# The order of a top-k selection's ranks and masks, of key transposes, stores and branch projections in a one-layer hybrid decoder step

**Profile.** One profiled execution on the slowest core, in us unless ns is written; L12 is line 12 of the kernel. 1 busy time (PEld: TensorE's weight loads), 2 busy tenths in 40 slices (PEclk: granted clock), 3 DMA queues, 4 the chain that ended last, 5 costly groups with the idle time before them and its releaser, 6 DMA issues.

```text
span 495.3 us, 9725 instructions
## 1 busy us (share of the span) xinstructions
PE 447.4 (90%) x3800; PEld 414.8 (84%) x3800; DVE 344.5 (70%) x672; ACT 266.5 (54%) x543; POOL 98.0 (20%) x95
## 2 busy tenths in 40 slices
PE   1799798597779999998998999999999999999997
PEld 1688597577568878886997998999999999989996
DVE  3566794999995557455577787888878888863351
ACT  4645465515256775566454556556666656544240
POOL 3370043012500047200074536000000010210000
PEclk9999899979988999999998999999999999999999
DMA  9997449517545269981353565666666654454501
GB/s 262 312 313 243 117 124 360 188 20 260 165 139 167 86 188 278 271 201 47 125 171 94 164 181 159 170 171 177 186 190 189 188 179 150 150 183 154 171 23 44
DMA packets 100498, 86.16 MB, mean 174 GB/s; under 512 B 3998, under 2 KB 93398, under 8 KB 100446
## 3 DMA queue, kind: packets, MB, share of 16 engines
q1 hardware_dynamic: 93570, 66.00, 46.1%
q0 software_dynamic: 5248, 18.88, 12.0%
q10 hardware_dynamic: 1636, 0.69, 0.5%
HBM read 81.67 MB, written 2.10 MB: 169 GB/s over the span
## 4 chain that ended last, share of the span: by engine, by line
PE 42%; DVE 28%; ACT 13%; issue 11%; DMA 2%; POOL 1%; ACTq 1%; SPq 1%; DVEq 0%
PE pw L1031 30%; ACT whi L702 9%; DVE wlo L1478 7%; DMA rot<-sqqg 2%; DVE cv L1885 2%; DVE flags L1577 2%; DVE glo L1891 2%; DVE cv L1882 2%; PE pw L1193 2%; PE pw L1145 2%; PE pw L1228 1%; PE pw L1244 1%; PE pw L1164 1%; POOL gates L640 1%; PE pw L1127 1%
## 5 line engine op out<-in xcount | busy, mean ns | idle before, releaser
L1478 DVE TENSOR_TENSOR wlo<-raw,whi 128x2048 fp32r<-128x2048 f32 (+3 forms) x59 | 131.9, 2235 | 51.9 <-ACT whi L702 47.0
L1031 PE MATMUL pw<-xhi,wlo 128*128 128x264 f32 x360 | 112.0, 311 | 8.4 <-DVE wlo L1478 2.9
L1031 PE MATMUL pw<-xlo,whi 128*128 128x264 f32 x360 | 104.7, 291 | 0.0
L1031 PE MATMUL pw<-xhi,whi 128*128 128x264 f32 x360 | 104.5, 290 | 0.0
L702 ACT ACTIVATE whi<-raw 128x2048 fp32r<-128x2048 f32 (+2 forms) x41 | 75.7, 1845 | 38.0 <-PE pw L1031 38.0
L1031 PE MATMUL pw<-nhi,wlo 128*128 128x264 f32 x320 | 91.6, 286 | 1.1 <-POOL nlo L681 0.8
L1031 PE MATMUL pw<-nlo,whi 128*128 128x264 f32 x320 | 90.7, 283 | 0.0
L1031 PE MATMUL pw<-nhi,whi 128*128 128x264 f32 x320 | 90.6, 283 | 0.0
L1031 PEld LDWEIGHTS pw<-xhi,wlo 128*128 128x128 f32 x360 | 70.2, 195 | 18.1 <-issue 15.6
L1031 PE MATMUL pw<-ghi,wlo 128*128 128x264 f32 x240 | 70.0, 292 | 4.1 <-DVE gates L1756 2.2
L1031 PEld LDWEIGHTS pw<-xlo,whi 128*128 128x128 f32 x360 | 70.5, 196 | 0.3 <-issue 0.2
(11 more groups left out here) (323 smaller groups left out, 693.1 us busy)
## 6 DMA issues: line engine op xcount, KB each, us to landing
raw<-in_w_up SPq DMA_DIRECT2D x44, 512.0 KB
raw<-in_w_in SPq DMA_DIRECT2D x10, 1024.0 KB
raw<-in_w_down SPq DMA_DIRECT2D x8, 1024.0 KB
raw<-in_w_in SPq DMA_DIRECT2D x13, 512.0 KB
raw<-in_w_out SPq DMA_DIRECT2D x4, 1024.0 KB
raw<-in_w_down SPq DMA_DIRECT2D x4, 768.0 KB
raw<-in_w_proj_a SPq DMA_DIRECT2D x4, 512.0 KB
raw<-in_w_proj_b SPq DMA_DIRECT2D x4, 512.0 KB
```

The costliest lines, as they stand in the source:

```text
L1031: ins = nc.tensor.matmul(bank[:, col:col + T], weight(w, k), x[:, chunk(k), :], start=(first and n == 0 and q == 0), stop=(last_ and n == ...
L1478: nc.vector.tensor_tensor(split_part(wlo, u, 0, n), raw_part(u, 0, n), split_part(whi, u, 0, n).bitcast(F32), ALU.subtract).then_inc(lo_do ...
```

**Old kernel.**

| what | value |
|---|---|
| time, median of 3 | 499.44 us (499.0 to 499.6) |
| the profiled execution's own time | 497.08 us |
| span of the profile | 495.3 us |
| TensorE (PE) busy | 447.4 us, 90% |
| VectorE (DVE) busy | 344.5 us, 70% |
| ScalarE (ACT) busy | 266.5 us, 54% |
| GpSimd (POOL) busy | 98.0 us, 20% |
| mean granted TensorE clock | 0.979 of full speed |
| chain that ended last, by engine | PE 42%, DVE 28%, ACT 13%, issue 11% |

**Reference program.**

```python
def dsa_attend(q, qi, wi, q_pos, k, v, ki, n_sel):
    ...
    logits = jnp.einsum('bthd,bsd->btsh', qi, ki) * (IDX_DIM ** -0.5)
    score = jnp.einsum('btsh,bth->bts', jax.nn.relu(logits), wi).astype(jnp.float32) * (IDX_HEADS ** -0.5)
    ...
    _, idx = lax.top_k(score, n_sel)
    ...
    ks = k[bidx, idx]
    vs = v[bidx, idx]
    ...
    p = jax.nn.softmax(s, axis=-1).astype(v.dtype)
    o = jnp.einsum('btkgn,btnkd->btkgd', p, vs)
    ...
def layer_forward(x, pos, past, conv_prev, lp, sweep):
    ...
    qa, ka, va, qi, ki, wi, qb, kb, vb, ga, gb = jnp.split(h @ w_in, offsets, axis=-1)
    ...
    merged = jax.nn.sigmoid(ga) * (o_a @ w_proj_a) + jax.nn.sigmoid(gb) * (o_b @ w_proj_b)
    x = x + merged @ w_out
    up = rms_norm(x, norm2) @ w_up
    ...
    x = x + (jax.nn.silu(a) * b) @ w_down
```

**Change tried.** The ranking and masking of the samples' selection is cut into four pieces at half tiles 38 to 41, and the mask is added at 44 instead of 35; the eight rounds stand at 24 to 35 instead of 25 to 32. ScalarE copies the key scores out of their PSUM banks at 33, and the prompt's attention waits for that copy instead of the mask. The key transposes are placed at an even rate, with the first row product one half tile sooner. SyncE issues the stores of keys and values. Branch a's inputs are split one half tile sooner, branch b's tiles rotate through four PSUM banks, and its last two merges are done by VectorE. The index tables of the gates, the scratch space of the ranks and some waits follow from that.

```diff
-TOP8_AT = [18, 19, 20, 21, 25, 27, 29, 31]
+TOP8_AT = [18, 19, 20, 22, 26, 29, 32, 34]
...
-for _b in range(NB):
-    place(STEPS_AT, 13 + _b, ("idx", _b))
...
-for _i in range(NB):
-    place(STEPS_AT, 22 + _i // 2, ("keya", _i))
-    place(STEPS_AT, 28 + _i // 2, ("keya", NB + _i))
+for _b in range(NB):
+    place(STEPS_AT, 12 + _b, ("idx", _b))
+for _i in range(2 * NB):
+    place(STEPS_AT, 20 + 3 * _i // 4, ("keya", _i))
...
-ROWS_AT = {("a", 0): 28, ("a", 1): 32, ("b", 0): 46, ("b", 1): 50}
+ROWS_AT = {("a", 0): 27, ("a", 1): 32, ("b", 0): 46, ("b", 1): 50}
...
-IDX_ROWS_AT = {0: 17, 1: 21}
-WEIGH_AT = 22
-LEVEL_AT = 25
-MASK_AT = 35
+IDX_ROWS_AT = {0: 17, 1: 20}
+WEIGH_AT = 21
+SPILL_AT = 33
+LEVEL_AT = (24, 25, 27, 28, 30, 31, 33, 35)
+TIES_AT = 38
+MASK_AT = 44
 MISC_AT = {-1: ["page"], 6: ["wtok"], 7: ["wdiag"], 15: ["sidx"], 16: ["own"], MASK_AT - 1: ["selfa"], 45: ["selfb"]}
 for _i in range(LEVELS):
-    place(MISC_AT, LEVEL_AT + _i, ("level", _i))
+    place(MISC_AT, LEVEL_AT[_i], ("level", _i))
...
-        eq_rank = srow[:, 0:PAST + 1]
+        ranks = [x[:].rearrange("p a t -> p (a t)")[:, 0:w] for x, w in ((rot, PAST // 2), (std, PAST // 2 + 1))]
...
+        def gate_slot(n):
+
+            return gates[:, (14, 15, 8, 9, 0, 1, 2, 3, 4, 5, 6, 7, 10, 11, 12, 13)[n], :]
...
+        def branch_bank(n):
+
+            return pw[(NT_IN + n) % (4 if n >= 8 else 2)]
...
+            def store_kv(i):
+
+                sp.wait_ge(stage_read, STEP_NO[("tok", i)] + 1)
+                w = HD if i == "ki" else P
+                name = {"ki": "idx_k", "ka": "a_k", "va": "a_v", "kb": "b_k", "vb": "b_v"}[i]
+                pat = "b (i p) d -> p (b i) d" if i == "ki" else "b (i p) k d -> p (b i) (k d)"
+                sp.dma_start(io["p_" + name][0].rearrange(pat, p=P), tok[i][:, 0:2, 0:w]).then_inc(kv_stored, 16)
+                pat = "b s d -> (b s) d" if i == "ki" else "b s k d -> (b s) (k d)"
+                sp.dma_start(io["s_" + name][0].rearrange(pat), tok[i][0:NB, 2, 0:w]).then_inc(kv_stored, 16)
...
+                for h in sorted(STEPS_AT):
+                    if h < HALVES and TILES[h // 2][0] == u - RAW:
+                        for what, i in STEPS_AT[h]:
+                            if what == "tok":
+                                store_kv(i)
...
-                    for m in range(4 * (u - U_PROJ - 3), 4 * (u - U_PROJ - 2)):
+                    for m in range(4 * (u - U_PROJ - 3), min(4 * (u - U_PROJ - 2), KD - 2)):
                         pool.wait_ge(acc_read, 8 + m + 1)
-                        nc.gpsimd.tensor_tensor(gates[:, 8 + m, :], gates[:, 8 + m, :], gates[:, m, :], ALU.add).then_inc(merged, 1)
+                        nc.gpsimd.tensor_tensor(gate_slot(8 + m), gate_slot(8 + m), gate_slot(m), ALU.add).then_inc(merged, 1)
...
-                    if t == 17:
-                        act.wait_ge(masked_a, 3)
-                    nc.scalar.activation(gates[:, t - 17, :], bank[:, 0:T], ACT.Tanh, scale=0.5).then_inc(in_read, 1)
+                    if t == 19:
+                        act.wait_ge(prepared, PREP_NO[("level", LEVELS - 1)])
+                    if t == 21:
+                        act.wait_ge(ties_dropped, 1)
+                    nc.scalar.activation(gate_slot(t - 17), bank[:, 0:T], ACT.Tanh, scale=0.5).then_inc(in_read, 1)
...
-                    act.wait_ge(act_order, order[0])
-                    act.wait_ge(stage_read, s + 1)
-                    name = {"ki": "idx_k", "ka": "a_k", "va": "a_v", "kb": "b_k", "vb": "b_v"}[i]
-                    pat = "b (i p) d -> p (b i) d" if i == "ki" else "b (i p) k d -> p (b i) (k d)"
-                    act.dma_start(io["p_" + name][0].rearrange(pat, p=P), tok[i][:, 0:2, 0:w]).then_inc(kv_stored, 16)
-                    pat = "b s d -> (b s) d" if i == "ki" else "b s k d -> (b s) (k d)"
-                    act.dma_start(io["s_" + name][0].rearrange(pat), tok[i][0:NB, 2, 0:w]).then_inc(kv_stored, 16)
...
-                wait_unit_used(act, U_PROJ - 1)
+                if br == "a":
+                    act.wait_ge(first_half_used, 1)
+                else:
+                    wait_unit_used(act, U_PROJ - 1)
...
-                if h == HALVES:
+                if h == HALVES - 1:
...
+                if h == SPILL_AT:
+
+                    act.wait_ge(rows_scored, 2)
+                    for half, bank in enumerate((pw[6], pw[3])):
+                        nc.scalar.activation(srow[:, 512 * half:512 * half + 512], bank[:, :], ACT.Copy).then_inc(rows_spilled, 1)
...
-                    act.wait_ge(merged, m + 1)
-                    nc.scalar.activation(ghi[:, m, :], gates[:, 8 + m, :], ACT.Copy, scale=0.5).then_inc(m_hi, 1)
+                    if m < KD - 2:
+                        act.wait_ge(merged, m + 1)
+                    else:
+                        act.wait_ge(merged_late, m - (KD - 2) + 1)
+                    nc.scalar.activation(ghi[:, m, :], gate_slot(8 + m), ACT.Copy, scale=0.5).then_inc(m_hi, 1)
...
-                    pe.wait_ge(masked_a, 3)
+                    pe.wait_ge(rows_spilled, 2)
...
-                bank_free(t)
+                if n in (9, 10):
+                    pe.wait_ge(att_masked, len(ATT))
+                elif n in (8, 11):
+                    pe.wait_ge(acc_read, {8: 7, 11: 8}[n])
+                elif n >= 12:
+                    pe.wait_ge(acc_read, n - 3)
+                else:
+                    bank_free(t)
...
-                    ins = split_product(pw[t % 2], weights(u, i), xhi, xlo, [k], lambda k: NJ * second + k, k == 0, k == NJ - 1)
+                    ins = split_product(branch_bank(n), weights(u, i), xhi, xlo, [k], lambda k: NJ * second + k, k == 0, k == NJ - 1)
...
+                    if h == HALVES - 2:
+                        ins.then_inc(first_half_used, 1)
...
+            def final_threshold():
+
+                done(nc.vector.tensor_scalar(thr[:], cand[:, 2:3].bitcast(F32), sgn[:], None, ALU.mult))
+
             def rank_ties():
 
-                done(nc.vector.tensor_scalar(thr[:], cand[:, 2:3].bitcast(F32), sgn[:], None, ALU.mult))
                 done(nc.vector.tensor_scalar(flags[:, 0:PAST + 1], sx[:], thr[:], None, ALU.is_gt, ALU.add, accum_out=ties[:]))
-                done(nc.vector.tensor_scalar(sxs[:, 0:PAST].rearrange("p (c t) -> p t c", t=CR), sx[:, 0:PAST].rearrange("p (t c) -> p t c", t=CR),
-                                             thr[:], None, ALU.is_equal))
-                done(nc.vector.tensor_scalar(sxs[:, PAST:], sx[:, PAST:], thr[:], None, ALU.is_equal))
-                done(nc.vector.tensor_tensor_scan(eq_rank, sxs[:], sxs[:], ties[:], ALU.add, ALU.max))
+                for n in range(2):
+                    c = slice(64 * n, 64 * n + 64)
+                    done(nc.vector.tensor_scalar(ranks[n][:, 0:PAST // 2].rearrange("p (c t) -> p t c", t=CR),
+                                                 sx[:, 0:PAST].rearrange("p (t c) -> p t c", t=CR)[:, :, c], thr[:], None, ALU.is_equal))
+                done(nc.vector.tensor_scalar(ranks[1][:, PAST // 2:], sx[:, PAST:], thr[:], None, ALU.is_equal))
+
+            def scan_ties():
+
+                done(nc.vector.tensor_tensor_scan(ranks[0], ranks[0], ranks[0], ties[:], ALU.add, ALU.max))
+                done(nc.vector.tensor_tensor_scan(ranks[1], ranks[1], ranks[1], ranks[0][:, PAST // 2 - 1:], ALU.add, ALU.max))
+
+            def weigh_ties():
+
+                for n in range(2):
+                    c = slice(64 * n, 64 * n + 64)
+                    done(nc.vector.scalar_tensor_tensor(out=sxs[:, 0:PAST].rearrange("p (t c) -> p t c", t=CR)[:, :, c],
+                                                        in0=sx[:, 0:PAST].rearrange("p (t c) -> p t c", t=CR)[:, :, c], scalar=thr[:],
+                                                        in1=ranks[n][:, 0:PAST // 2].rearrange("p (c t) -> p t c", t=CR), op0=ALU.is_equal, op1=ALU.mult))
+                done(nc.vector.scalar_tensor_tensor(out=sxs[:, PAST:], in0=sx[:, PAST:], scalar=thr[:], in1=ranks[1][:, PAST // 2:],
+                                                    op0=ALU.is_equal, op1=ALU.mult))
 
             def drop_rest():
 
-                done(nc.vector.tensor_scalar(flags[:, 0:PAST + 1], sx[:], thr[:], NEG, ALU.is_lt, ALU.mult))
-                for c, v in ((slice(0, PAST), "p (c t) -> p t c"), (slice(PAST, PAST + 1), "p (c t) -> p t c")):
-                    t = CR if c.start == 0 else 1
-                    done(nc.vector.scalar_tensor_tensor(out=sx[:, c].rearrange("p (t c) -> p t c", t=t), in0=eq_rank[:, c].rearrange(v, t=t),
-                                                        scalar=float(TOPK_S), in1=sxs[:, c].rearrange(v, t=t), op0=ALU.is_gt, op1=ALU.mult))
-                done(nc.vector.scalar_tensor_tensor(out=sx[:], in0=sx[:], scalar=NEG, in1=flags[:, 0:PAST + 1], op0=ALU.mult, op1=ALU.add))
+                done(nc.vector.tensor_scalar(sxs[:], sxs[:], float(TOPK_S), NEG, ALU.is_gt, ALU.mult))
```

(38 more changed lines are left out.)

**Outcome.** New time over old: 0.9864, so faster.

The changed kernel takes 492.36 us (median of 4, 491.65 to 493.88) against 499.38 us for the kernel before on the same chip: ratio 0.9864, 95% interval 0.9839 to 0.9889, 7.0 us faster. A second comparison, on another chip, gave 493.37 us against 499.35 us: ratio 0.9882, interval 0.9846 to 0.9918. The two profiled executions are 497.08 us and 491.96 us, so the traces have only 5.1 us of the 7.0 us; the profiled execution of before lies 2.3 us under its median. What follows accounts for those 5.1 us. The same holds for the other traces of this document: each is one execution, and it can lie some microseconds off its kernel's median.

A forecast was written before the change was run, and what follows sets the result against it. The prediction took the chain of waits through VectorE, not TensorE, to bound the kernel between 80 and 165 us. Its terms, 8 - 1.5 + 1 + 1.5 + 1 = 10 us, gave 489.5 us, range 484.5 to 496 us.

The forecast's parts named there:

- That VectorE limits TensorE there, and that its leaving work pays 8 us: Between 80 and 165 us waits run through nearly full VectorE; some 11 us of ranks and masks leaving wins 8 us.
- 1.5 us lost where they arrive: After 145 us, where VectorE has 6.4 us of slack in 20, the arriving ranks and masks cost only 1.5 us.
- the order of the key turns: Counted as nothing, together with stores by SyncE: they move issue time off ScalarE, which isn't the limit.
- The clock gives back 1 us: TensorE's granted clock may give back 1 us more when TensorE idles less.
- The split of branch a, 1.5 us: Beginning half a tile sooner, it takes most of a 2.1 us wait off TensorE; 1.5 us in the sum.
- Four banks and two merges on VectorE, 1 us: In the branches, four banks and the two merges on VectorE are worth about 1 us more, as an estimate.
- The strongest way to the other side: Ranks and masks between the prompt's softmax steps idle TensorE 11 us and 2 us more: 501.5 us; chance of slower 0.09.

**Why the prediction was right in direction and in range, and where its terms were wrong.**

The main cause of the gain: between half tiles 24 and 40 of the input projection VectorE, not TensorE, set the pace. That stretch became 14.2 us shorter, 52.2 instead of 66.4 us, and VectorE's work in it became 14.2 us less, with 5.4 us idle in both kernels. The ranks and masks, some 11 us, were taken out of it, all but 1.7 us, and put where VectorE had been half idle; the softmax of the first two heads, some 3 us, slid behind half tile 40 with them. Over half tiles 24 to 48 VectorE has 73 us of work in both kernels, but the stretch takes 84.3 us instead of 90.3 us, since VectorE idles 11.6 us in it instead of 17.0 us. TensorE's idle time in it fell from 16.3 to 11.4 us. With the ranks left in the crowd, and only the key transposes, top-8 searches and index rows at their new places and the rounds begun one half tile sooner, the kernel took 500.0 us against 499.35 us before: nothing. With the ranks and the rest moved and the old places kept it took 495.7 us; with both, 492.4 and 493.4 us.

The start of each half tile is read off a trace by counting the weight products, 12 for each half tile, so the times by half tile come from one execution of each kernel. In the five traces with the places of the changed kernel half tiles 24 to 40 took 50.6 to 55.7 us, against 66.4 us before; half tiles 40 to 48 took 32.0 to 32.1 us in all four traces with the ranks in the order of the changed kernel.

- **That VectorE limits TensorE there, and that its leaving work pays 8 us, held.** With the ranks moved and the places of rounds and transposes as before, half tiles 24 to 40 took 57.9 us instead of 66.4 us, 8.5 us less. In the changed kernel half tiles 34 to 40, where the ranks had stood, took 9.0 us less: TensorE's idle time fell from 6.35 to 0.77 us, and the granted clock rose from 0.85 to 1.00.
- **The step that failed: "1.5 us lost where they arrive".** The traces show 8.2 us given back between half tiles 40 and 48. With the ranks and masks left out the kernel takes 487.7 us, and these half tiles take 6.3 us less, 25.8 instead of 32.1 us; so 6.3 us is theirs. Of the rest 0.85 us is work of TensorE that moved there too. The prediction took an average slack, 6.4 us of VectorE idle in 20 us, as if 11 us of work could be poured into it. But the pieces stand in a queue that was already full, in front of softmax steps on which ScalarE and then TensorE depend: ScalarE waited 5.12 us, TensorE 3.47 and 0.99 us, and the granted clock then fell to 0.53 for 5 us; against the kernel without ranks the lower clock cost 2.7 us and the idle time 3.6 us. Putting the softmax steps first in each half tile did not help, 493.9 us: a wait of 6.06 us then fell on the second pair of heads. That speaks for the amount of work in a short stretch and against the order; pieces spread wider were not tried.
- **A term that the sum lacked, the places of the rounds and key transposes (the prediction counted the order of the key turns as nothing and did not price the rest).** With the old places of rounds, top-8 searches, index rows and transposes the changed kernel is 495.7 us, 2.3 to 3.3 us slower; half tiles 24 to 48 take 89.9 us, 5.6 us more. In the kernel before, transposes, searches and index rows at their new places gained nothing by the medians. What the places are worth appears once the ranks are gone, since they fill the room (3.7 us of idle VectorE between half tiles 34 and 40) that otherwise stays empty. The transposes and the spread of the rounds were not tried apart, so which of them does it is open. Between half tiles 24 and 34 the changed kernel gained 5.2 us. The first 24 half tiles lost 1.2 us, for a reason that is open. The stores by SyncE and ScalarE's copy of the key scores were not tried by themselves.
- **"The clock gives back 1 us" did not come.** The mean granted clock is 0.979 in both traces: between half tiles 34 and 40 it rose from 0.85 to 1.00, and between 40 and 48 it fell from 1.00 to 0.89.
- **The split of branch a, 1.5 us:** TensorE's wait for it fell from 2.1 to 0.6 us, and the way from half tile 64 to branch tile 0 from 6.26 to 4.69 us; the next two tiles then took 0.8 us longer (5.30 for 4.52 us), so half remained, and a gain was left at branch tile 8 in all five traces with the new split (19.6 us from half tile 64, 20.4 to 21.9 us with the old one).
- **Four banks and two merges on VectorE, 1 us, did not come:** output tile 0 starts 1.4 us sooner after branch tile 8, but the first two output tiles then took 9.91 us instead of 7.85 us, at a granted clock of 0.66 between 260 and 265 us. In four other traces with the same branch code they took 8.8, 8.8, 9.7 and 9.7 us, in two others with the old code 6.9 us. Over both pieces of work together, 0.8 us is lost on average. With all branch parts put back the kernel took 495.5 us; 0.5 us (by the same pieces of work in eight traces) to 3 us (by the medians) for the branch parts together is all that the runs allow to say.
- **The strongest way to the other side**, that TensorE would idle behind the ranks among the softmax steps, was real in its mechanism, but smaller: the ranks and masks cost 6.3 us there, of 8.2 us given back and 14.2 us won, not the 13 us that it forecast.

So the total came out near the forecast (7.0 us faster where 10 us were forecast) in part by luck, because two errors stood against each other: nothing for the places, and much too little for the give-back. The forecast of 10 us is also not quite comparable with the traces, which differ by 5.1 us while the medians differ by 7.0 us; where the other 1.9 us lie no trace shows.

In the changed kernel's trace the mask of the first pair of heads, 0.29 us of work, starts at 140.87 us, right behind the flags of the ranks, which stand ahead of it in VectorE's program. The Trainium skill, "DVE: scalar operands, raw-bit mode, write accounting and state across instructions", section "5. Flops that outlive an instruction", says that the vector engine's queue is a single one that keeps its order; the trace agrees.

**What to carry to other kernels.**

Before work is moved into an engine's idle time, find what stands behind it in that engine's queue and who waits for that, and compare the moved work with the idle time up to that point, not with an average over 20 us. A change of places can be worth nothing while other work stands in the way and 2 to 3 us once that is gone, so judge a table of places with the work in its new place. Before a term is taken from one trace, look at the same stretch in other traces of the same code. Marks made by counting products, the same piece of work in each trace, show where time is won and given back; windows by time blur it.

**What the runs showed of the hardware.**

Idle time of TensorE cost clock as well, where it was long: the ranks cost 3.6 us in idle time and 2.7 us in clock between half tiles 40 and 48. In the changed kernel 3.5 us of idle time between 140 and 145 us was followed by granted clocks of 0.53 and 0.79; with the softmax steps first, 2.7 us of idle time in the same window was followed by 1.00, but 4.3 us between 155 and 160 us by 0.50. The Trainium skill, "TensorE: Matmul & The Clock Gate", section "What's actually happening", says that a gate in front of the array is set by how busy the engine has been recently; these rows agree in kind: 4.3 us of idle time was followed by 0.50, 2.7 us once by 1.00.

The same program does not meet the same clock each time. The first trace of the changed kernel and, behind it, the second (windows):

```profile
90.00:95.00 5.00, 3.50 (x26) 3.18 (x27) 4.79 (x10) 2.33 (x5) 0.00 (x0) 1.00 0.64 173
95.00:100.00 5.00, 5.00 (x46) 4.10 (x48) 4.55 (x17) 3.07 (x6) 0.00 (x0) 1.00 0.46 158
...
90.00:95.00 5.00, 1.96 (x16) 1.75 (x15) 4.75 (x11) 1.25 (x3) 0.00 (x0) 0.97 0.50 161
95.00:100.00 5.00, 4.74 (x27) 4.05 (x27) 4.62 (x16) 2.30 (x4) 0.00 (x0) 0.69 0.71 206
```

Half tiles 24 and 25 took 7.15 us in the first and 9.89 us in the second. Differences of 1 to 3 us between single traces in such a stretch are therefore not to be explained by the code.
